# A hybrid conv and gMLP decoder layer on 8 cores: the last 528 token columns streamed as 264 + 264 instead of 512 + 16

## The edit

Prompt columns 1536 to 2047 and the 16 sample columns were one part of 512 and one of 16 columns; they become two parts of 264 columns, 1536 to 1799 and 1800 to 2063. This holds in the gate stage (4 pairs of parts) and in the head stage (8 pairs). The numbers of matmuls, weight loads, SiLU and u operations stay. In the head stage the second part's product is written in two VectorE operations, 248 prompt columns with the rest of the last `tm` and 16 sample columns with `vnT`. The waits on `dve_mb` follow: the buffer of the last `tm` is free after the fifth product of a head instead of the fourth, and output tiles 14 and 15 wait for the fifth product of the last head.

```diff
+U_COLS = [(0, 512), (512, 512), (1024, 512), (1536, 264), (1800, 264)]
+G_COLS = [(0, 256), (256, 256), (512, 256), (768, 256)] + U_COLS[2:]
@@ TensorE: gate, head_in, out_proj, out_proj_last
-                feature_major(bk, s, PARTS[p][0], PARTS[p][1]).then_inc(pe_g, 1)
+                feature_major(bk, s, G_COLS[p][0], G_COLS[p][1]).then_inc(pe_g, 1)
...
-                col, n = (512 * b, 512) if b < 4 else (SEQ, NS)
-                feature_major(bk, s, col, n).then_inc(pe_b, 1)
+                feature_major(bk, s, U_COLS[b][0], U_COLS[b][1]).then_inc(pe_b, 1)
...
-                            pe.wait_ge(dve_mb, 36 + t // 4)
+                            pe.wait_ge(dve_mb, 36 + t // 4 if t < 14 else 40)
...
-                pe.wait_ge(dve_mb, 39)
+                pe.wait_ge(dve_mb, 40)
@@ ScalarE: gate, head_gate
-                col, n = PARTS[p][0:2]
+                col, n = G_COLS[p]
...
-                cols = 512 if b < 4 else NS
+                cols = U_COLS[b][1]
@@ VectorE: head_u, spatial, head_mix
-                cols = 512 if b < 4 else NS
+                cols = U_COLS[b][1]
...
-                    dve.wait_ge(dve_mb, (i - 2) // 4 * 5 + (i - 2) % 4 + 1)
+                    dve.wait_ge(dve_mb, (i - 2) // 4 * 5 + (1, 2, 3, 5)[(i - 2) % 4])
...
-                n, i = h * 5 + b, h * 4 + b
+                n, i = h * 5 + b, h * 4 + min(b, 3)
+                col = U_COLS[b][0]
+                at0 = col % 512
+                cols = min(U_COLS[b][1], 512 - at0)
                 dve.wait_ge(dve_ug, n + 1)
-                if b < 4:
-                    dve.wait_ge(dve_tm, i + 1)
-                    dve.tensor_tensor(out=mixB[:, h, 512 * b:512 * (b + 1)], in0=tm[:, i % 2, :], in1=ug[:, n % 2, :],
-                                      op=ALU.mult).then_inc(dve_mb, 1)
-                else:
+                dve.wait_ge(dve_tm, i + 1)
+                ins = dve.tensor_tensor(out=mixB[:, h, col:col + cols], in0=tm[:, i % 2, at0:at0 + cols],
+                                        in1=ug[:, n % 2, 0:cols], op=ALU.mult)
+                if b == 4:
                     if h == 0:
                         dve.wait_ge(dve_vt, 2)
-                    dve.tensor_tensor(out=mixB[:, h, SEQ:NTOK], in0=vnT[:, h, :], in1=ug[:, n % 2, 0:NS],
-                                      op=ALU.mult).then_inc(dve_mb, 1)
+                    ins = dve.tensor_tensor(out=mixB[:, h, SEQ:NTOK], in0=vnT[:, h, :], in1=ug[:, n % 2, cols:cols + NS],
+                                            op=ALU.mult)
+                ins.then_inc(dve_mb, 1)
```

## The program it belongs to

```python
def _layer(x, conv_buf, chunk_len, norm_g, w_in, conv_w, conv_b, a_ln_g, a_ln_b,
           b_ln_g, b_ln_b, w_s, b_s, w_out):
    h = _rmsnorm(x, norm_g)
    z = h @ w_in
    a_val, a_gl, a_gate, b_u, b_v, b_gate = jnp.split(
        z, [W_A, 2 * W_A, 3 * W_A, 3 * W_A + W_B, 3 * W_A + 2 * W_B], axis=-1)
    a_in = a_val * jax.nn.sigmoid(a_gl)
    a_seq = jnp.concatenate([conv_buf, a_in], axis=1)
    a_conv = _depthwise_conv_valid(a_seq, conv_w, conv_b)
    a_out = jax.nn.silu(_layernorm(a_conv, a_ln_g, a_ln_b)) * jax.nn.silu(a_gate)
    vn = _layernorm(b_v, b_ln_g, b_ln_b)
    vc = vn.reshape(n, t // chunk_len, chunk_len, B_HEADS, B_HEAD_DIM)
    gated = _spatial_gate(vc, w_s, b_s).reshape(n, t, W_B)
    b_out = b_u * gated * jax.nn.silu(b_gate)
    y = x + jnp.concatenate([a_out, b_out], axis=-1) @ w_out
```

## Where the time went without the edit

| | |
|---|---|
| time, median of 3 runs (lowest to highest) | 518.58 us (518.08 to 518.72) |
| the profiled execution: time, span of the slowest core | 518.63 us, 517.1 us |
| spans of the 8 cores | 514.4 to 517.1 us |
| granted TensorE clock, mean of each core | 0.994 to 0.999 |
| TensorE matmuls busy | 505.3 us, 98% of the span |
| VectorE, ScalarE, GpSimd busy | 301.1, 176.3, 90.9 us |
| share of TensorE in the chain of work that ended last | 93% |
| part of that chain on the matmuls of `feature_major` | 31% |

### Its profile

How to read it: one execution, slowest core, us unless ns; L and a number is a source line. 1 busy time by engine, 2 the same in 40 slices (tenths; PEclk the granted TensorE clock), 3 DMA queues, 4 the chain that set the end, 5 groups by cost and what they waited for, 6 DMA issues and landing times.

```text
span 517.1 us, 9235 instructions; the slowest of 8 cores (514.4 to 517.1 us)
## 1 busy us (share of the span) xinstructions
PE 505.3 (98%) x3339; PEld 287.7 (56%) x3339; DVE 301.1 (58%) x638; ACT 176.3 (34%) x257; POOL 90.9 (18%) x121
## 2 busy tenths in 40 slices
PE   6999999999999999999999999999999999999995
PEld 2689545666767766655544455455454444444443
DVE  1545445124585699867589787776675333434534
ACT  2668642111111111144234735447451011111112
POOL 2114211018044080031123100020000000001000
PEclk9899999999999999999999999999999999999998
DMA  7996966807244262450010689769331643334542
GB/s 217 328 327 202 208 161 121 190 10 141 52 84 84 32 123 44 73 94 13 1 53 12 117 101 195 113 98 148 44 54 27 230 141 146 136 132 162 178 154 82
DMA packets 49808, 62.39 MB, mean 121 GB/s; under 512 B 36059, under 2 KB 36491, under 8 KB 49219
## 3 DMA queue, kind: packets, MB, share of 16 engines
q1 hardware_dynamic: 43843, 45.25, 32.1%
q0 software_dynamic: 5632, 16.25, 18.8%
q10 hardware_dynamic: 288, 0.29, 0.2%
HBM read 60.16 MB, written 11.13 MB: 138 GB/s over the span
## 4 chain that ended last, share of the span: by engine, by line
PE 93%; issue 2%; DMA 2%; DVE 1%; ACT 1%; POOL 0%; POOLq 0%; DVEq 0%; SPq 0%; ACTq 0%
PE pp L369 31%; PE pp L414 21%; PE pp L525 20%; PE pp L454 11%; PE pp L428 4%; DMA s_xf<-x 2%; PE pp L353 1%; PE pp L479 1%; PE pp L335 1%; PE pp L537 1%; PE pp L407 0%; ACT s_junk L613 0%; PE pp L508 0%; DVE s_xh L847 0%; POOL s_smx L1252 0%
## 5 line engine op out<-in xcount | busy, mean ns | idle before, releaser
L369 PE MATMUL pp<-s_xT,s_ring 128*128 128x512 bf16 (+2 forms) x1088 | 175.0, 317 | 0.7 <-DVE s_tm L993 0.5
L369 PEld LDWEIGHTS pp<-s_xT,s_ring 128*128 128x128 bf16 x1088 | 92.6, 97 | 77.5 <-issue 1.7
L414 PE MATMUL pp<-s_ring,s_xT 128*128 128x512 bf16 x384 | 85.0, 379 | 0.0
L414 PEld LDWEIGHTS pp<-s_ring,s_xT 128*128 128x128 bf16 x384 | 54.5, 145 | 25.9
L525 PE MATMUL pp<-s_WO,s_mixA 128*128 128x512 bf16 x240 | 56.7, 379 | 0.0
L525 PE MATMUL pp<-s_WO,s_mixB 128*128 128x512 bf16 x240 | 56.7, 379 | 0.0
L649 ACT ACTIVATE s_th<-pp 128x512 f32<-128x512 f32 x32 | 19.1, 598 | 108.2 <-PE pp L414 108.2
L883 DVE SCALAR_TENSOR_TENSOR s_X<-s_th,pp 128x256 bf16<-128x256 f32 x64 | 24.0, 416 | 48.5 <-ACT s_th L649 48.4
L748 ACT ACTIVATE s_yjunk<-s_yb 128x1024 bf16<-128x1024 f32 (+1 forms) x16 | 16.9, 1057 | 89.7 <-DVE s_yb L1076 89.7
L897 DVE TENSOR_SCALAR s_T<-s_Wl,s_M 128x384 bf16<-128x384 bf16 x128 | 41.7, 398 | 0.0
L1278 POOL TENSOR_SCALAR s_rowsf<-s_X 32x2048 f32<-32x2048 bf16 x6 | 32.2, 5373 | 47.6 <-DVE s_aS L878 47.4
(11 more groups left out here) (136 smaller groups left out, 516.2 us busy)
## 6 DMA issues: line engine op xcount, KB each, us to landing
s_xf<-x SPq DMA_DIRECT2D x16, 512.0 KB, 15.1
s_ring<-w_in POOLq DMA_DIRECT2D x16, 512.0 KB, 6.7
s_yb<-x SPq DMA_DIRECT2D x16, 512.0 KB, 4.2
y<-s_yb SPq DMA_DIRECT2D x15, 512.0 KB, 2.9
s_wst<-w_in SPq DMA_DIRECT2D x4, 1024.0 KB, 17.5
s_WO<-w_out POOLq DMA_DIRECT2D x8, 512.0 KB, 8.8
s_vW<-w_in POOLq DMA_DIRECT2D x4, 512.0 KB, 9.7
s_st<-st SPq DMA_DIRECT2D x4, 480.0 KB, 11.7
```

The lines of the kernel that those rows point to most:

```text
L369: ins = pe.matmul(out=bk[:, j * 512:j * 512 + n], lhsT=ring[:, s, k, j * 128:(j + 1) * 128], rhs=xT[:, k, col:col + n], start=(k == 0), st ...
L414: ins = pe.matmul(out=bk[:, j * 512:(j + 1) * 512], lhsT=xT[:, k, 2 * u + j:SEQ:PH], rhs=w, start=(k == 0), stop=(k == 7))
```

## On the chip

About level: a run takes 0.42% less time than it did.

| | before | after |
|---|---|---|
| median | 518.64 us | 516.53 us |
| ratio | | 0.9958, 95% interval 0.9948 to 0.9969 |
| profiled execution: time, span of its slowest core | 518.63, 517.1 us | 516.53, 515.0 us |
| spans of the cores | 514.4 to 517.1 us | 512.4 to 515.0 us |

The change saves 0.42%, which is 2.2 us (1.6 to 2.7). One of the seven executions of each kernel ran slowly (604.34 and 614.14 us); the medians are of all seven, and the ratio leaves those two out.

A forecast was written before the change was run, and what follows sets the result against it. TensorE, busy for 98% of the span, was taken to bound the kernel: 518.6 us, less 3.0 for 12 shorter pairs, plus 0.5 for the wait for sample columns, gives 516.1 us, range 515.0 to 517.8 us.

The forecast's parts named there:

- The price of a pair: Gate and head stages: a 264-column part takes 1.80 us, a pair 3.61 instead of 3.86, saving 0.25 us each.
- The 34 ns: Gate and head stages: 192 matmuls of 16 columns hold TensorE for 6.6 us, 34 ns each, because each brings a weight load.
- The wait for the sample columns: Gate stage, first slot's second part: TensorE idles about 0.5 us until ScalarE has written the transposed sample columns.
- the reason why 264 columns are enough: Both stages: each weight load of 97 ns hides behind a 264-column matmul; 256-column matmuls already take 109 ns.
- The strongest case against the change: Both stages: 384 matmuls of 264 columns each wait some 20 ns, costing 7.7 us, 523.8 us; slower by over 0.2%: 0.03.
- the room in the head stage: Head stage: one more VectorE operation per head fits, as ScalarE and VectorE have idle time and four bank pairs give room.

## Looking back

### Why the prediction was right, and which of its steps were not

The forecast was 516.1 us, from 3.0 us saved by shorter pairs and 0.5 us lost to a new wait. 516.53 us was measured against 518.64 before, 2.2 us less.

**The main cause.** In 12 pairs of parts, 16 matmuls of 16 columns, each with its own weight load, held TensorE for about 26 ns each, though 16 columns stream in 7 ns at the rate of the long matmuls (0.415 ns a column, from 109.4 ns with 256 columns and 215.6 ns with 512). With 264 + 264 columns the same 528 columns, 32 weight loads and 32 matmuls take 3.60 us instead of 3.86. Splitting 448 + 80 also gives 3.60 us, and 496 + 32 gives 3.75. So a matmul with its load costs the longer of two things, the stream of its columns (columns / 2.4 + 2.6 ns, fitted to parts of 256, 264 and 512 columns) and a floor of 25 to 26 ns. The gain is the part of the floor that 16 columns left empty: 12 x 0.26 = 3.1 us.

"TensorE: Matmul & The Clock Gate" of the Trainium skill, section "Back-to-back issue gap", gives about 25 ns as the issue floor for 1 to 64 columns; the 25 to 26 ns of these runs agree. It gives N / 2.4 + 2.5 ns as the gap of an isolated matmul at full clock; the 215.6 ns that 512 columns took in a stream agree with that. The same section names about 131 ns as the sustained spacing of matmuls of 512 columns with their weight loads; here the stream shows 215.6 ns, and the measurement decides.

**The price of a pair** was right: forecast 3.61 us by scaling a part of 256 columns, measured 3.60. The 34 ns that the prediction named for each 16-column matmul were a misreading: it divided busy time (6.6 us by 192), and busy time counts the long end of the last matmul in each group. The spacing is 26 ns. The sum didn't use the 34 ns.

**The wait for the sample columns** was right. The second part of the first weight slot now holds the 16 sample columns, which ScalarE writes only while the first part runs: forecast about 0.5 us, measured 0.57. The trace before had both times, the first part's end and ScalarE's writing of those columns. With the transposes one part earlier, that wait was gone and 0.39 us of it came back in the gate stage; 0.16 us of the rest was lost at the transposes, as the normalised sample rows were ready only at 65.08 us.

**Wrong step: the reason why 264 columns are enough.** The prediction said that a weight load of 97 ns needs a matmul at least as long to hide behind, and held 264 against that. With 448 + 80 columns the 80-column matmuls held TensorE for 36 ns each and a pair was no slower, so the 97 ns of a load record don't have to be covered by one matmul: loads and matmuls overlap more deeply. The sum was unharmed, since 264 columns clear either bar; that is luck of the split that was chosen. The same reasoning applied to 448 + 80 columns would have given a pair of 4.6 us and a time near 527 us, and that kernel measured 514.75 us against 517.94 before. The strongest case against the change, 20 ns of waiting for each of 384 matmuls, rested on the same premise. The trace before spoke against it: matmuls of 16 columns passed at 26 ns with load records of 97 ns.

**Wrong step: the room in the head stage.** The prediction said that four pairs of banks and idle time on the other engines absorb the change. In seven heads they do. From the second spatial group of head 1 to the output projection TensorE took 98.81 us before and 97.02 after, 1.79 us less for seven pairs, the full 0.26 for each. In head 0 they don't. There the normalisation of the convolution output occupies ScalarE, VectorE's spatial factor is done late, and the first part of head 1 needs the very banks from which VectorE reads it. TensorE waited there already before the change, 0.55 us. That grew to 0.80 us, and from head 0's first spatial group to the second of head 1 TensorE took 19.72 us before and 19.69 after. With 496 + 32 columns, whose pair is 0.11 us shorter, the wait was 0.65 us. The prediction's sum has no term for it, and 0.25 us of the saving was lost there. What TensorE gains between the start of the chain behind such a wait and the wait itself is worth nothing; what it gained before head 0, 0.35 us, moved that chain too and was kept.

**The sum by the runs**: 3.1 - 0.57 - 0.25 = 2.3 us, against 2.2 (1.6 to 2.7) measured. The heads alone gave 1.85 us where 2.1 - 0.25 was to be expected.

**What stays open.** Every matmul of this kernel has its own weight load, 3339 loads for 3339 matmuls, so no run shows how much of the floor is the load's and how much the matmul's. The head-0 wait was read from traces only; no run took it away. The spread of executions (0.3 us and more) is as large as the terms of 0.25 and 0.57 us, so these rest on the distances in the traces, not on the times.

### What to carry to other kernels

A matmul with its own weight load has a floor, about 25 ns here, so a remainder of 16 columns costs nearly as much as 60 would (an estimate: 60 / 2.4 + 2.6 = 27.6 ns against 26 measured for 16); join it to its neighbour and split again so that both pieces stream longer than the floor. How the columns are split above it didn't matter to TensorE (264 + 264 and 448 + 80 took the same 3.60 us), so choose the split by its other effects: a long first piece leaves time for late inputs of the second. Before adding up savings of the busiest engine, mark every wait it already has, however short: a saving just ahead of one is lost until the chain behind that wait is shorter too.

### What the runs showed of the hardware

Records of the weight loads of `feature_major` last 95 to 99 ns, yet pairs of load and matmul pass every 25 to 26 ns with 16 or 32 columns, and an 80-column pair takes the 36 ns of its stream. The records overlap: in the trace with the early transposes, eight loads of 90 ns each lie within 0.28 us. So the length of a load's record is no measure of what a load costs the stream. The granted clock stayed at its upper level (2.4 GHz), 0.993 to 0.999 on average on every core in the profiled executions before and after.
